# Another order of small steps in four attention mixers that run between a product's tiles

**Profiler page.** One profiled execution on the slowest core, in us unless ns is written; L12 is line 12 of the kernel. 1 busy time (PEld: TensorE's weight loads), 2 busy tenths in 40 slices (PEclk: granted clock), 3 DMA queues, 4 the chain that ended last, 5 costly groups with the idle time before them and its releaser, 6 DMA issues.

```text
span 2273.7 us, 28968 instructions
## 1 busy us (share of the span) xinstructions
PE 2171.2 (95%) x11637; PEld 1845.7 (81%) x11637; DVE 1266.6 (56%) x1823; ACT 1107.5 (49%) x1780; POOL 159.9 (7%) x154
## 2 busy tenths in 40 slices
PE   8899999989999999999998999999999999988889
PEld 6789878868888888888887888879988888877877
DVE  5454554565545555555566444755566557766555
ACT  6453455554444444444445445644455556675423
POOL 1001020010000000000001000000002000001331
PEclk9999999989999999999999999999999999999999
DMA  7655555446566566565665666745557645544225
GB/s 225 195 149 159 149 144 180 164 142 188 187 190 192 187 188 191 185 193 188 200 198 176 195 193 177 211 139 151 155 164 244 221 150 150 169 143 146 67 82 195
DMA packets 202470, 393.53 MB, mean 173 GB/s; under 512 B 12753, under 2 KB 51929, under 8 KB 200928
## 3 DMA queue, kind: packets, MB, share of 16 engines
q1 hardware_dynamic: 195072, 361.73, 52.5%
q0 software_dynamic: 7264, 29.95, 3.8%
HBM read 383.17 MB, written 8.45 MB: 172 GB/s over the span
## 4 chain that ended last, share of the span: by engine, by line
PE 89%; DVE 4%; ACT 4%; issue 1%; DMA 1%; POOL 0%; SPq 0%; DVEq 0%; ACTq 0%
PE gemm L1132 26%; PE gemm L1134 26%; PE gemm L1133 26%; PE bank L1115 4%; DVE w_lo L2050 1%; ACT w_hi L1645 1%; PE bank L1207 1%; ACT arena L1946 1%; ACT arena L1684 1%; PE bank L1522 1%; PE bank L1512 0%; DVE arena L2057 0%; PE bank L1234 0%; PE bank L1233 0%; PE bank L1528 0%
## 5 line engine op out<-in xcount | busy, mean ns | idle before, releaser
L2050 DVE TENSOR_TENSOR w_lo<-w_raw,w_hi 128x1024 fp32r<-128x1024 f32 (+5 forms) x712 | 872.5, 1230 | 724.6 <-ACT w_hi L1645 723.3
L1645 ACT ACTIVATE w_hi<-w_raw 128x1024 fp32r<-128x1024 f32 (+5 forms) x712 | 726.5, 1025 | 662.8 <-PE gemm L1134 619.5
L1132 PE MATMUL gemm<-w_hi,xA_hi 128*128 128x512 f32 (+6 forms) x1952 | 763.0, 391 | 10.6 <-DVE w_lo L2050 10.6
L1134 PE MATMUL gemm<-w_hi,xA_lo 128*128 128x512 f32 (+6 forms) x1952 | 744.0, 381 | 0.0
L1133 PE MATMUL gemm<-w_lo,xA_hi 128*128 128x512 f32 (+6 forms) x1952 | 743.7, 381 | 0.0
L1132 PEld LDWEIGHTS gemm<-w_hi,xA_hi 128*128 128x128 f32 x1952 | 371.3, 190 | 71.0 <-DVE w_lo L2050 13.6
L1134 PEld LDWEIGHTS gemm<-w_hi,xA_lo 128*128 128x128 f32 x1952 | 370.3, 190 | 60.6
L1133 PEld LDWEIGHTS gemm<-w_lo,xA_hi 128*128 128x128 f32 x1952 | 371.5, 190 | 55.6
L1132 PE MATMUL gemm<-w_hi,xB_hi 128*128 128x512 f32 x896 | 355.1, 396 | 0.0
L1134 PE MATMUL gemm<-w_hi,xB_lo 128*128 128x512 f32 x896 | 350.1, 391 | 0.0
L1133 PE MATMUL gemm<-w_lo,xB_hi 128*128 128x512 f32 x896 | 349.6, 390 | 0.0
(11 more groups left out here) (336 smaller groups left out, 1240.1 us busy)
## 6 DMA issues: line engine op xcount, KB each, us to landing
w_raw<-in_w_up SPq DMA_DIRECT2D x128, 512.0 KB, 3.7
w_raw<-in_w_down SPq DMA_DIRECT2D x128, 512.0 KB, 4.2
w_raw<-in_ev_w_in SPq DMA_DIRECT2D x112, 512.0 KB, 3.6
w_raw<-in_w_in SPq DMA_DIRECT2D x64, 512.0 KB, 3.8
w_raw<-in_od_w_in SPq DMA_DIRECT2D x64, 458.0 KB, 3.9
w_raw<-in_w_out SPq DMA_DIRECT2D x32, 512.0 KB, 3.7
w_raw<-in_ev_w_out SPq DMA_DIRECT2D x32, 512.0 KB, 4.4
w_raw<-in_od_w_in SPq DMA_DIRECT2D x32, 512.0 KB, 4.5
```

The lines of the kernel that those rows point to most:

```text
L1132: pe.matmul(out, xh, hi, start=(k0 + j == 0), stop=False)
L1134: t = pe.matmul(out, xl, hi, start=False, stop=(k0 + j == nk - 1))
L1645: act.activation(k.w_hi[:, j % SPLIT_SLOTS, 0:GRAN * w], piece, ACT.Copy).then_inc(s["w_hi_made"], 1)
L2050: dve.tensor_tensor(k.w_lo[:, slot, cols], k.raw[:, j % RAW_SLOTS, cols], k.w_hi[:, slot, cols].bitcast(F32), ALU.subtract).then_inc(s["w_ ...
```

**Old kernel.**

- median of 3 runs: 2279.7 us (2274.19 to 2280.01)
- the profiled execution: 2274.98 us, span 2273.7 us, granted clock 0.983
- TensorE busy: 2171.2 us (95%)
- VectorE busy: 1266.6 us (56%)
- ScalarE busy: 1107.5 us (49%)
- chain that ended last: PE 89%, DVE 4%, ACT 4%, issue 1%, DMA 1%
- PE bank L1115 (transposes), in the chain: 4%
- PE bank L1207 (scores), in the chain: 1%

**Reference program.**

```python
def hybrid_mixer(h, w_in, w_out, cmp_pe, phik_w1, phik_w2, phiv_w1, phiv_w2, fox_bias, rel_bias):
    proj = h @ w_in
    ...
    o_a = nsa_attention(qa_g, heads(kca), heads(vca), heads(ksa), heads(vsa), heads(kwa), heads(vwa), ga,
                        cmp_pe, phik_w1, phik_w2, phiv_w1, phiv_w2, rel_bias[:, 0:hm])
    o_b = moba_attention(heads(qb), heads(kb), heads(vb), rel_bias[:, hm:2 * hm])
    log_f = jax.nn.log_sigmoid((fc + fox_bias).astype(jnp.float32)).transpose(0, 2, 1)
    o_c = fox_attention(heads(qc), heads(kc), heads(vc), log_f)
    o_d = dilated_attention(heads(qd), heads(kd), heads(vd), rel_bias[:, 2 * hm:3 * hm])
    ...
    return o @ w_out
```

**Modification.** Queries and keys are transposed alternately (q, k, q, k instead of q, q, k, k; in the sparse mixer k, q, q instead of q, q, k). Each transposed half is remembered by itself, and a pair of heads waits only for the half of queries and of keys that it reads. The sparse mixer's gates are put behind its transposes. The gate columns of the fox mixer come five steps behind the sums instead of three, and one step more stands ahead of the sparse mixer's output.

```diff
-    def pairs(self, mixer, what, n):
-        for i in range(0, n, 2):
-            b = 2 + i // 2 % 2
+    def pairs(self, mixer, *steps):
+
+        for n, (what, i) in enumerate(steps):
+            b = 2 + n % 2
             u = self.use(b)
             self.add("pairs", mixer=mixer, what=what, i=i, b=b, u=u)
-            self.at["pairs", mixer] = (b, u + 1)
+            self.at["pairs", mixer, what, i] = (b, u + 1)
             yield
...
     def plain(self, m, at):
-        yield from self.pairs(m, "q", 4)
-        yield from self.pairs(m, "k", 4)
+        yield from self.pairs(m, ("q", 0), ("k", 0), ("q", 2), ("k", 2))
...
         self.add("fox_sums")
-        yield
-        yield
-        yield
+        for _ in range(5):
+            yield
         u = self.at["fox_cols"] = self.use(3)
...
         self.add("toeplitz", m=0)
-        self.add("nsa_gates")
         self.add("cmp_loads")
...
-        yield from self.pairs(0, "q", 4)
-        yield from self.pairs(0, "k", 2)
+        yield from self.pairs(0, ("k", 0), ("q", 0), ("q", 2))
+        self.add("nsa_gates")
...
             self.add("cmp_weigh", tt=tt, u=u)
             yield
+        yield
         yield from self.mixer_out(0)
...
-        at, n_at = order.at["pairs", k.item(n)[0]]
-        e.wait_ge(k.bank_read[at], n_at)
+        m, _, h = k.item(n)
+        i = h % 4 if m == 0 else h // 2
+        for what, part in (("q", i), ("k", 0 if m == 0 else i)):
+            at, n_at = order.at["pairs", m, what, part // 2 * 2]
+            e.wait_ge(k.bank_read[at], n_at)
```

**Forecast.** The prediction took TensorE, busy for 95% of the span, to bound the kernel. Gains of 5.3 us less 1.5 us given back made about 4 us net of 2279.7 us: 2276 us forecast, range 2269 to 2283 us.

**Effect.** The edit hardly moved the run time (-0.22%).

| | before | after |
|---|---|---|
| median of 7 runs each | 2279.0 us (2274.19 to 2280.39) | 2273.31 us (2269.34 to 2275.81) |
| ratio of the times | | 0.9978, 95% interval 0.9969 to 0.9988 |
| span of the profiled execution | 2273.7 us | 2270.1 us |
| TensorE busy | 2171.2 us (95%) | 2173.5 us (96%) |
| granted clock, whole span | 0.983 | 0.983 |

The kernel is 0.22% faster. The change touches the stretch up to the second normed input only. The first transposes of that input (L1115 before, L1114 after) begin at 493.76 us before and 490.56 us after, so 3.2 of the two spans' 3.6 us lie ahead of them. The profiled execution of before took 2274.98 us, near the fastest of its runs, so the two traces show less than the two medians.

The account below looks back on a forecast made before the run.

Parts of the forecast that it names:

- sum of gains: The four waits' gains plus returned clock loss: 0.4 + 1.7 + 0.9 + 1.1 + 1.2 = 5.3 us.
- TensorE bounds the stretch, and only waits in its queue count: Over roughly 80 to 400 us no work is removed; gain only where a small step makes the weight product wait.
- Gates away from the sparse mixer's start, 0.4 us: At the sparse mixer's start TensorE waits 4.0 us for a copy; moving the gates gives about 0.4 us.
- Output of the sparse mixer, 1.7 us: The sparse mixer's output transposes wait 1.7 us; a step between hides that.
- half of the clock's loss back, 0.9 us: At the sparse mixer's output, an estimated 1.8 us lost at 1.2 GHz; perhaps half returns, 0.9 us.
- Gate columns two steps later, 1.1 us: Fox mixer's gate columns wait 2.26 us for the probabilities' copy; two steps later, half counted, 1.1 us.
- Wait per half of queries and keys, 1.2 us near 399 us: Scores wait 1.2 us for the last copy of queries and keys; a wait per half removes it.
- Moved slots, a loss of 1.5 us: The added step moves later mixers one slot against the product's tiles, putting other steps side by side; 1.5 us given back.

**Why the prediction came out right.**

The time was forecast as 2276 us in a range of 2269 to 2283 us, a small gain under 0.3%. It was 2273.3 us against 2279.0 us. The sum of gains was 5.3 us, and TensorE's idle time in the mixers' stretch fell by 5.1 us. That the two are close is luck: the 5.3 us hold 0.9 us of clock, which is no idle time, a loss of 1.5 us was still to come off, and several terms went another way.

**Main cause.** Most of the gain comes from the one added step ahead of the sparse mixer's output. It hides that output's wait and, by moving every later mixer one slot against the weight product's tiles between which the mixers' steps are laid, changes which steps stand side by side on TensorE. With it taken out of the whole change the ratio to before was 0.9999 (0.9987 to 1.0011), no gain; added alone to the kernel before it gave 0.9989, and the whole change gave 0.9978 and, run again, 0.9983. In the traces, idle time of TensorE behind the sparse mixer's start was 29.6 us before, 27.2 us with the step alone, 25.7 us with the whole change and 28.1 us with the whole change but the step. So the step takes 2.4 of the 3.9 us, with the other parts or without them, and the other parts 1.5 us. The step's part is borne out by the times as well; that of the others is read from idle time alone.

**TensorE bounds the stretch, and only waits in its queue count: right.** No work was removed. Idle time fell from 33.6 to 28.5 us. The Trainium skill ("PSUM — Partial Sum Buffer", Engine vs sequencer instructions) says that matmuls start in program order and that VectorE's queue is strictly first in, first out. The trace agrees for VectorE: its copy began at 83.78 us, right behind the weight split that it is queued after.

**Gates away from the sparse mixer's start, 0.4 us: right.** The copy starts 1.15 us behind the start of the weight split, against 1.66 us before and 1.67 us with the gates put back: 0.5 us. The wait fell by more, 3.96 to 2.75 us, but with the gates moved it was also 3.94, 3.97 and 4.86 us in other kernels. It goes with the arrival of the weights that are split first: with the gate columns back, ScalarE waited 1.26 us for the transfer ahead of the last split, which began at 83.93 us, and with the whole change 0.39 us, and it began at 82.63 us.

**Output of the sparse mixer, 1.7 us: right; half of the clock's loss back, 0.9 us: wrong.** The wait of 1.66 us went. The granted clock over 240 to 260 us stayed at 0.91, with a stretch at 1.2 GHz from 249 to 252 us although the engine no longer waited there. With the whole change but the gates or the gate columns put back it was 1.00 there, and a stretch at 1.2 GHz stood at 287 to 294 us instead; the term was a guess about something that this order of steps does not fix.

**Gate columns two steps later, 1.1 us: wrong in its cause.** Their wait of 2.26 us went, but by the added step: with the columns back at their old distance and all else kept, they had no wait either, and idle time behind the first wait was the same 25.7 us. With the later columns and without the added step their wait was 0.67 us, and a weighing behind them waited 1.4 us more.

**Wait per half of queries and keys, 1.2 us near 399 us: wrong in place and size.** The added step alone removed that wait. It put the second mixer's scores right behind their transposes instead, and there a wait of 0.69 us appears with the single wait. The wait per half removes that one. Only with the added step taken out does it remove the 1.2 us that were counted.

**Moved slots, a loss of 1.5 us: the step that failed.** The shift of the later mixers was treated as a small cost; it was the largest term on both sides, and in sum a gain. Beside the waits of the output, the gate columns and the scores near 399 us it took away waits that no term had: 1.21 us at 349 us, 0.78 us at 421 us and 0.95 of 1.62 us at 280 us, 2.9 us together. It brought two weighings that wait 2.19 us (288 us) and 1.76 us (305 us), 3.95 us, as VectorE emptied the bank only behind a weight split in its queue (at 288 us the split began at 286.15 us and the emptying at 287.46 us). All in all idle time fell by 2.4 us with the step alone, where a loss of 1.5 us and a gain of 1.7 us at the output had been put down.

**The clock elsewhere: no term.** The trace of the whole change has a stretch at 1.2 GHz at 109 us that before does not have, which took 1.6 us. It lies 140 us ahead of the added step, so the moved slots did not make it.

The traces show 3 to 4 us where the medians show 4.4 to 5.7 us. The executions of one kernel differ with the granted clock: of 50 executions of before, the nine at 0.983, as in its trace, took 2274.1 to 2275.9 us, and the twelve at 0.980 or less took 2278.3 to 2284.3 us. What sets the clock from one execution to the next was not settled, and neither was why the weighing at 308 us waits 2.50 us with the added step alone and 1.7 to 1.8 us wherever two of the other three parts are made with it.

**What to carry to other kernels.**

Where small steps of one engine are laid between the tiles of a large product, an added or removed step is not local: look in the trace at every later pair of dependent steps and ask whether a tile lies between them. A dependency made finer, such as a wait per half, pays only where the two steps are neighbours; judge it together with the order, since here it removed one wait with the added step (0.69 us) and another without it (1.2 us). Compare variants by idle time of the bound engine, with the clock kept apart, as the latter moved by more than the effects sought.

**What the runs showed of the hardware.**

- One wait of 1.83 us, behind the same work, was followed by matmuls at 1.2 GHz in five of eight traces (512 columns 0.43 us apart; 1.6 us lost, as read from the whole change against before) and by 2.4 GHz in three. In those three the wait ended between 109.1 and 109.3 us; in the five it ended at 107.9, 108.0, 109.5, 109.9 and 111.1 us. The same program gave the same stretch in two traces. The Trainium skill ("TensorE: Matmul & The Clock Gate", What's actually happening) says that a clock gate, set by how busy the array was recently, works on a free-running window, so that the point of change depends on where in it the first matmul lands. That moving a wait by 1 us went with its penalty being there or not is in keeping with this; but no run moved only the window, and the two traces of one program did not differ, so the cause is not shown.
- TensorE's busy time for one and the same work in this stretch was 396.4 to 402.1 us over the eight traces, a spread of more than the idle time that the whole change saves. It grew with the time at 1.2 GHz, from 13.6 us (396.4 and 397.2 us busy) over 17.0 us (398.4 to 398.7 us) and 23.8 us (400.9 and 401.1 us) to 27.3 us (402.1 us).
- A kernel that differed from the whole change only in a step near 290 us had another first wait at 84 us, 3.94 against 2.75 us, twice seen for the whole change (2.75 and 2.69 us). No run here shows what makes the weights arrive otherwise.
